# The Q projection of the next head moved into the attention loop, with a second QT buffer

### What does this kernel compute?

```python
h = rmsnorm(x, norm_mix_g[l])
proj = h @ w_in[l]
q, k, v, lru_u, lru_g = jnp.split(proj, [...], axis=-1)
attn_out = diff_attention(q.reshape(B, S, H, 2, d), k.reshape(B, S, H, 2, d),
                          v.reshape(B, S, H, V_HEAD_DIM), lam, subln_g[l], lambda_init)
...
# diff_attention, for one block of 128 queries
s = jnp.einsum('bhiqd,bhikd->bhiqk', qblk, kt).astype(jnp.float32)
s = jnp.where(dist >= 0, s - slopes * dist, -jnp.inf)
p = jax.nn.softmax(s, axis=-1)
p = p[:, :, 0] - lam * p[:, :, 1]
return jnp.einsum('bhqk,bhkd->bhqd', p.astype(v.dtype), vt)
...
mix = jnp.concatenate([attn_out, lru_out], axis=-1)
x = x + mix @ w_out[l]
x = x + jnp.square(jax.nn.relu(rmsnorm(x, norm_mlp_g[l]) @ w_up[l])) @ w_down[l]
return rmsnorm(x, final_g)
```

### Which lines change?

`QT` gets a second buffer. `q_proj` becomes the generator `q_tasks`, which gives control back after each of its four chunks of 512 queries. Inside the loop it is chained behind the V blocks of the next head and uses the same rotation of three banks; the call of `q_proj` behind `k_proj` at the end of a head goes. Both halves of a chunk are evicted by VectorE, where one was evicted by ScalarE. The first head's Q projection stays ahead of the loop.

```diff
--- before.py
+++ after.py
@@ -497,9 +497,9 @@
                 wqk_bb = [kb.buf("wqk")] * 2
                 KT = [sb("KT0", [128, 2, T], BF, sD)] * 2
                 KT_b = [kb.buf("KT")] * 2
-                QT = [sb("QT0", [128, 2, TO], BF, sD)] * 2
-                QT_b = [kb.buf("QT")] * 2
-                aug_d = [kb.dsem(f"aug{i}") for i in range(3)]
+                QT = [sb(f"QT{i}", [128, 2, TO], BF, sD) for i in range(2)]
+                QT_b = [kb.buf("QT") for _ in range(2)]
+                aug_d = [kb.dsem(f"aug{i}") for i in range(4)]
                 Vh2 = [sb(f"Vh{i}", [128, 32, 129], BF, sD) for i in range(2)]
                 V_b2 = [kb.buf("V") for _ in range(2)]
                 for i in range(2):
@@ -561,37 +561,47 @@
                         kb.op("dve", lambda e: e.tensor_copy(out=KT[s][0:64, 1, tsl], in_=pb[64:128, :]),
                               reads=[pbb], writes=[KT_b[s]])
 
-                def q_proj(h, nb):
+                def q_tasks(h, nb):
                     s = h % 2
                     w, wb = wqk_b[s], wqk_bb[s]
                     for m in range(2):
-                        kb.dma(QT[0][64:68, m, :], qaug[h], aug_d[2], writes=[QT_b[0]])
+                        kb.dma(QT[s][64:68, m, :], qaug[h], aug_d[2 + s], writes=[QT_b[s]])
                     for tc in range(4):
-                        pb, pbb = next_bank(0, nb)
+                        if nb == 1:
+                            pb, pbb = P[srot[0] % 3], Pb[srot[0] % 3]
+                            srot[0] += 1
+                        else:
+                            pb, pbb = next_bank(0, nb)
                         tsl = slice(tc * 512, (tc + 1) * 512)
                         for c in range(8):
                             kb.op("pe", lambda e, c=c: e.matmul(pb[:], lhsT=w[:, c, 0:128], rhs=hTo[:, c, tsl],
                                                                 start=(c == 0), stop=(c == 7)),
                                   reads=[wb, hTo_b], writes=[pbb], signal=(c == 7))
-                        kb.op("act", lambda e: e.activation(out=QT[0][0:64, 0, tsl], in_=pb[0:64, :], func=AF.Copy,
-                                                            scale=0.125),
-                              reads=[pbb], writes=[QT_b[0]])
-                        kb.op("dve", lambda e: e.tensor_scalar(out=QT[0][0:64, 1, tsl], in0=pb[64:128, :], scalar1=0.125,
+                        kb.op("dve", lambda e: e.tensor_scalar(out=QT[s][0:64, 0, tsl], in0=pb[0:64, :], scalar1=0.125,
                                                                scalar2=None, op0=ALU.mult),
-                              reads=[pbb], writes=[QT_b[0]])
+                              reads=[pbb], writes=[QT_b[s]])
+                        kb.op("dve", lambda e: e.tensor_scalar(out=QT[s][0:64, 1, tsl], in0=pb[64:128, :], scalar1=0.125,
+                                                               scalar2=None, op0=ALU.mult),
+                              reads=[pbb], writes=[QT_b[s]])
+                        yield
+
+                def chain(*gens):
+                    for g in gens:
+                        yield from g
 
                 load_wqk(0)
                 for _ in v_tasks(0, 3):
                     pass
                 k_proj(0, 3)
-                q_proj(0, 3)
+                for _ in q_tasks(0, 3):
+                    pass
                 for h in range(NH):
                     hs_ = h % 2
                     Vh, V_b = Vh2[hs_], V_b2[hs_]
                     nxt_tasks = None
                     if h + 1 < NH:
                         load_wqk(h + 1)
-                        nxt_tasks = v_tasks(h + 1, 1)
+                        nxt_tasks = chain(v_tasks(h + 1, 1), q_tasks(h + 1, 1))
                     tiles = [(I, m, kbk) for I in range(4) for m in range(2) for kbk in range(8 * I + 8)]
 
                     def geom(I, kbk):
@@ -719,7 +729,6 @@
                             for _ in nxt_tasks:
                                 pass
                             k_proj(h + 1, 3)
-                            q_proj(h + 1, 3)
                             if h + 1 == NH - 1:
                                 prefetch_x1()
                         if debug and h == 0 and I == 0:
```

### Where does the old version spend its time?

How to read it: one execution, slowest core, us unless ns; L and a number is a source line. 1 busy time by engine, 2 the same in 40 slices (tenths; PEclk the granted TensorE clock), 3 DMA queues, 4 the chain that set the end, 5 groups by cost and what they waited for, 6 DMA issues and landing times.

```text
span 1697.9 us, 24821 instructions; the slowest of 8 cores (1689.2 to 1697.9 us)
## 1 busy us (share of the span) xinstructions
PE 1195.7 (70%) x7776; PEld 647.5 (38%) x7776; DVE 867.3 (51%) x1563; ACT 662.0 (39%) x1135; POOL 435.9 (26%) x573
## 2 busy tenths in 40 slices
PE   1343344554267887788788889484999999999972
PEld 0011122222155664565466456231444444444431
DVE  2994666576633323332332331257556655664577
ACT  2441555554504673566357478021221122112221
POOL 1776666656611001000100000334311121211000
PEclk9855666666578998898899999697999999999986
DMA  5563000000020001001000330510413131310014
GB/s 168 198 245 102 1 0 1 1 1 0 1 59 20 1 2 40 2 1 22 19 2 2 92 110 2 153 46 20 154 50 100 50 99 51 100 50 26 1 50 148
DMA packets 53294, 93.02 MB, mean 55 GB/s; under 512 B 3568, under 2 KB 16112, under 8 KB 53136
## 3 DMA queue, kind: packets, MB, share of 16 engines
q1 hardware_dynamic: 53168, 91.43, 17.1%
HBM read 83.03 MB, written 8.39 MB: 54 GB/s over the span
## 4 chain that ended last, share of the span: by engine, by line
PE 57%; DVE 19%; issue 8%; POOL 6%; DMA 4%; ACT 4%; DVEq 1%; SPq 0%; POOLq 0%; ACTq 0%
PE P L874 13%; PE P L860 13%; PE P L644 8%; PE P L625 4%; PE P L540 4%; PE P L799 3%; PE P L556 3%; PE P L455 2%; DVE rtA L295 2%; PE P L573 2%; POOL uc L396 2%; DVE yb L839 1%; DMA xst<-xf 1%; DVE att L688 1%; PE P L620 1%
## 5 line engine op out<-in xcount | busy, mean ns | idle before, releaser
L635 ACT ACTIVATE pt<-P 128x512 bf16<-128x512 f32 (+3 forms) x640 | 304.2, 537 | 152.5 <-PE P L625 97.2
L644 PE MATMUL P<-Vh,pt 128*128 128x129 bf16 x2176 | 251.0, 230 | 10.9 <-DVE Osb L672 7.8
L860 PE MATMUL P<-hTo,wup_g 128*128 128x512 bf16 x1024 | 223.9, 381 | 12.9 <-POOL hTo L789 12.9
L863 ACT ACTIVATE sqm<-P 128x512 f32<-128x512 f32 x128 | 76.4, 597 | 365.4 <-PE P L860 348.1
L877 DVE TENSOR_TENSOR hT<-P,hT 128x512 f32<-128x512 f32 x256 | 177.0, 692 | 57.9 <-PE P L874 28.4
L644 PEld LDWEIGHTS P<-Vh,pt 128*128 128x128 bf16 x2176 | 166.0, 102 | 97.4 <-issue 64.6
L625 PE MATMUL P<-QT,KT 68*128 68x512 bf16 x384 | 155.6, 411 | 39.1 <-DVE Vh L543 38.4
L860 PEld LDWEIGHTS P<-hTo,wup_g 128*128 128x128 bf16 x1024 | 100.3, 98 | 135.7 <-issue 15.9
L701 POOL TENSOR_TENSOR sm<-sm,mhalf 128x4 f32<-128x4 f32 x16 | 16.1, 1009 | 476.0 <-DVE sm L696 476.0
L874 PE MATMUL P<-lru_mixT,wdn_g 128*128 128x512 bf16 x512 | 117.6, 393 | 24.7 <-DVE hT L877 17.9
L407 PE MATMUL P<-ucbf,wgate_b 128*128 128x512 bf16 x32 | 18.7, 586 | 156.1 <-POOL ucbf L404 144.4
(11 more groups left out here) (119 smaller groups left out, 1954.6 us busy)
## 6 DMA issues: line engine op xcount, KB each, us to landing
xst<-xf SPq DMA_DIRECT2D x8, 2048.0 KB, 10.0
wst<-wup SPq DMA_DIRECT2D x64, 256.0 KB, 3.3
wst<-wdn SPq DMA_DIRECT2D x64, 256.0 KB, 3.3
xst<-xo SPq DMA_DIRECT2D x4, 2048.0 KB, 8.3
hT<-xo SPq DMA_DIRECT2D x4, 2048.0 KB, 20.1
yT<-yb SPq DMA_DIRECT2D x8, 1024.0 KB, 4.5
wst<-wqkv SPq DMA_DIRECT2D x32, 192.0 KB, 3.4
wst<-wout SPq DMA_DIRECT2D x16, 256.0 KB, 3.8
```

The costliest lines, as they stand in the source:

```text
L635: kb.op("act", lambda e: e.activation(out=ptt[:, col0:512], in_=sps[:, col0:512], func=AF.Exp), reads=[spsb], writes=[pttb])
L644: kb.op("pe", lambda e, qi=qi, i=i: e.matmul(PO[qi][:, 0:129], lhsT=ptt[:, qi * 128:(qi + 1) * 128], rhs=Vh[:, kbk, :], start=(kbk == 0), ...
L860: kb.op("pe", lambda e, c=c: e.matmul(pb[:], lhsT=wup_g[s][:, c, j * 128:(j + 1) * 128], rhs=hmT[:, c, tsl], start=(c == 0), stop=(c == 7) ...
L863: kb.op("act", lambda e: e.activation(out=q[:], in_=pb[:], func=AF.Square), reads=[pbb], writes=[qb_])
```

### How fast was the old version?

| | |
|---|---|
| median time (3 runs, 1698.67 to 1698.94) | 1698.81 us |
| time of the profiled execution | 1699.38 us |
| its span, slowest of 8 cores | 1697.9 us (all cores 1689.2 to 1697.9) |
| TensorE matmul busy | 1195.7 us, 70% |
| VectorE busy | 867.3 us, 51% |
| ScalarE busy | 662.0 us, 39% |
| GpSimd busy | 435.9 us, 26% |
| chain that ended last, by engine | PE 57%, DVE 19%, issue 8%, POOL 6%, DMA 4%, ACT 4% |
| Q projection (L573) in that chain | 6.92 us for each of the four heads |

### What happened to the run time?

The kernel now needs 0.91% more time.

The changed kernel took 1716.68 us (median of 9 runs), the kernel before 1700.08 us beside it. The ratio is 1.0091, with a 95% interval of 1.0078 to 1.0104: slower by some 15.5 us. A few disturbed runs lie far above both and are left out of the ratio. The profiled execution's span is 1715.0 us on its slowest core (1703.0 to 1715.0).

A forecast was written before the change was run, and what follows sets the result against it. Taking the loop as bound by ScalarE (0.50 us a tile), it put 9.7 us against 6.9 saved: 2.8 us lost a head, 8.4 in three, plus 0.7; 1698.8 + 9.1 = 1707.9 us. Predicted 1707.5 us, 8 in 10 within 1701 to 1714.

The forecast's parts named there:

- The end of a head gives back 6.92 us of the projection.: End of a head, TensorE alone: the Q projection's 6.92 us leave the chain at three of four heads, 20.8 us.
- The loop has little idle TensorE time to give.: Loop where the tasks land: ScalarE sets 0.50 us a tile, TensorE needs 0.45 us a tile between scores.
- The first task's evictions queue behind VectorE's closing chain, and TensorE stops at the third tile behind it.: After group I = 2: VectorE's chain runs 602.56 to 611.9 us; TensorE stops at tile 103, before at tile 105.
- The three later tasks cost 5.9 us a head.: Loop, last three tasks: each with three tiles 3.1 us against 1.5, plus about 0.4 us bank wait; 5.9 us together.
- 0.4 us a task: Loop, later tasks: about 0.4 us where a score bank waits for 1.4 us of evictions.
- 9.7 forecast: Loop, cost for one head: 1.3 us resuming, 2.5 us for five tiles, 5.9 us for three tasks; 6.9 us saved.
- five tiles at 0.5 us, or 2.5: Loop after the stop: tiles 101 to 105 are still to do, 2.5 us a head.
- Beside that only 0.7 us, ahead of the first head.: Before the first head: the second VectorE eviction adds 0.7 us.
- A longer stop at a low clock could add some.: TensorE's stop in the loop: if longer and at a low clock, it could add some time; no size given.
- the forecast of +9 us: Whole kernel: 8.4 us lost in three heads plus 0.7 us, 1698.8 + 9.1 = 1707.9 us; slower 0.82.

### Why the forecast had the direction and not the size

The change moves the Q projection of the next head, 32 matmuls of 512 columns, from the end of a head into the attention loop. The main cause of the loss: the four tasks of eight matmuls found no idle time of TensorE to hide in where they land, the last group of a head's tiles (group 3), and the three rotating score banks add waits. The group took 47.7 us in place of 36.8, while the end of a head became only 7.2 us shorter: 10.9 - 7.2 = 3.8 us lost a head (rounded from 3.76), 11.3 us in three heads, of about 15.5 us measured (ratio 1.0091, interval 1.0078 to 1.0104). With the same code but the projection run behind K again, the kernel came back to 1.0009 (0.9993 to 1.0025) of the kernel before.

What the 10.9 us consist of was taken apart one piece at a time:

- **The stop behind VectorE's chain: 1.0 us net.** With the tasks begun at tile 113, after the chain and the transposes, the group took 46.7 us and the kernel 1.0064 (1.0041 to 1.0087).
- **The wait for a score bank: 2.4 us.** With the chunk also in the bank of the transposes, the group took 44.3 us and the kernel 1.0020 (1.0008 to 1.0032). A round of one task and three tiles fell from 4.0 to 3.56 us.
- **The tasks themselves: the remaining 7.5 us**, about what the end of a head gives back. Of these, 6.9 us are the 32 matmuls at the full clock, and the waits of a chunk for the evictions of the one before, 0.2 to 0.4 us each, come on top.

Whether finer pieces would be cheaper was not settled. With one matmul after every tile the group took 45.7 us, but TensorE then waited 1.2 us for the evictions at each of three chunks; with gaps between the chunks it took 45.4 us, but one wait had grown from 0.39 to 1.77 us, with a stretch at the low clock behind it. Compared at the same granted clock of 0.96, single matmuls took 43.4 us and eights 44.1. Less the longer waits, both runs of single matmuls would come to about 42 us (45.7 less 3.6, and 43.4 less 1.4; estimates), 2 us a head under the eights.

Point by point:

- *"The end of a head gives back 6.92 us of the projection."* Right: 6.3, 7.0 and 8.2 us at the three heads, 21.5 in all against 20.8 forecast.
- *"The loop has little idle TensorE time to give."* Right, and the reason for the outcome. Before, the starts of the score matmuls lay 0.49 us apart against 0.45 where TensorE sets the pace, some 2 us in the group's 48 tiles of full width (an estimate), for 6.9 us of matmuls.
- *"The first task's evictions queue behind VectorE's closing chain, and TensorE stops at the third tile behind it."* Right in every step: `attb` ended at about 618.1 us, the two evictions of 0.69 us followed, and the score tile started at 619.54 after a wait of 4.28 us. The Trainium skill states in "PSUM — Partial Sum Buffer", section "Engine vs sequencer instructions", that VectorE's queue is strict first in, first out and that matmuls start and complete in program order. The trace agrees: with its matmuls done by about 614.4 us, the bank was evicted only after the chain, and no later matmul passed the waiting one for 4.28 us. The wait was 5.94 us in 21 of 24 cases. This step weighed less than its length suggests, since TensorE had stopped here before too, for 3.8 us.
- *"The three later tasks cost 5.9 us a head."* This is the term that was mis-sized. From the second task to the third it took 5.4 us (620.02 to 625.45), from the third to the fourth 4.0 us, and the round behind the fourth another 4.0 us, where 3.5 had been reckoned for each and 1.5 is what three tiles take without a task. The second task ran at the low clock right after the stop and held TensorE for 3.1 us, not 1.73. The wait for the bank was put at 0.4 us a task; the waits shown on core 2 are 0.5 to 0.8 us, and late in the group a head took 2.4 us less with the chunk in another bank. The whole group came out at 10.9 us against 9.7 forecast, 3.7 us more in three heads.
- *What made this error look small.* From the end of `attb` to the scores of tile 113 the changed kernel took 15.4 us on core 2, where the terms of the forecast give 12.2. But the kernel before took 4.2 us there on core 1, where the forecast had put five tiles at 0.5 us, or 2.5: its first tiles behind the stop ran at the low clock too (0.54 granted in the first 3.7 us), at 0.86 us each. That 9.7 us came as near to 10.9 as it did is in part luck. The rows of the kernel before on core 1, VectorE's and then TensorE's (the last two starts show the pace of 0.49 us):

```profile
611.07 1.14 DVE L705 SCALAR_TENSOR_TENSOR attb<-att,sm,pv 128x128 bf16<-128x128 f32 x4 [1.25 <-POOL sm L701]
```

```profile
612.74 0.63 PE L625 MATMUL P<-QT,KT 68*128 68x512 bf16 x1
...
613.60 0.63 PE L625 MATMUL P<-QT,KT 68*128 68x512 bf16 x1
...
616.42 0.38 PE L625 MATMUL P<-QT,KT 68*128 68x512 bf16 x1
...
618.44 0.38 PE L625 MATMUL P<-QT,KT 68*128 68x512 bf16 x1
...
618.93 0.38 PE L625 MATMUL P<-QT,KT 68*128 68x512 bf16 x1
```

- *"Beside that only 0.7 us, ahead of the first head."* Ahead of the first head it was 1.1 us, and the other stretches of the attention stage, which the forecast put at nothing, add 3.7 us. Of these, 1.7 us are in the last head, which runs no tasks at all: on core 0, its first stretch after group 0 had about 9 us at a clock of 0.50 in the changed kernel and some 3 us at 0.55 in the kernel before. The kernel with the tasks begun at tile 113 shows both lengths in one execution, 20.1 us at a mean clock of 0.92 on core 0 and 22.4 us at 0.77 on core 1. The kernel with Q back behind K shows the same surplus in these other stretches (373.4 us, changed 373.9, before 369.2), so it does not come from the place of Q. What it does come from was not settled.
- *"A longer stop at a low clock could add some."* Only as far as which work falls under it: the time at the low clock in this group, worked out from the granted clock as twice (1 - clock) times the length, was 6.7 us on most cores both before and after.

So the forecast of +9 us missed two terms of about the same size, +3.7 us for the tasks and +4 us outside them, and the time lies above the range that ended at 1714.

The Trainium skill says in "Perfetto Trace Analysis", section "Optimization Strategy", that where the most-contended engine changes over a kernel's regimes, interleaving the regimes may improve performance. Here the trace bounds that: the regime of the projection is all TensorE, and the regime that it was mixed into had some 2 us of TensorE's time free in 36 us (the estimate above) apart from its one long wait, less than a third of what was moved in; in pieces of eight matmuls none of it was gained.

### What carries over to other kernels?

Before work is moved into a loop "to hide it", add up the idle time of the engine that does the work in the very stretch where it will land, and leave out waits that have another cause. Count it from the distances between starts, not from the busy time: here some 2 us of 36 were free (an estimate) for 6.9 us of matmuls. Then count the buffers that the moved work borrows: a chunk in a rotating score bank holds it until two evictions of 0.69 us are through, and they stand in line behind whatever VectorE was given before. Even the best of the shapes tried, late and in a bank of its own, only drew level with running the projection in one piece.

### What did the runs show of the hardware?

- With single matmuls in the loop and gaps between the chunks, a wait of 1.77 us on TensorE was followed on core 1 by 9.3 us with a granted clock of 0.58, 0.50 and 0.82 (full speed is 2.4 GHz, the low level 1.2). On core 2 the same wait at the same tile was followed by 4 us at 0.61 and 4 us at 0.96, about half as much time at the low level. The low clock behind a short wait can thus cost more than the wait (some 3.4 us on core 1, an estimate: half of the 6.9 us at the low level), and not the same on every core. The length of the wait alone does not tell: with tasks of eight begun at tile 113, a stop of 2.28 us on core 0 was followed by no low clock, the whole group standing at 1.00.
- The Trainium skill gives in "TensorE: Matmul & The Clock Gate", section "Wait — 56ns, not 53.3ns?", a spacing of 426.7 and 215.7 ns for back-to-back matmuls of 512 columns at the two levels. The traces agree: 32 of them took 6.92 us at the full clock (216 ns each), and in the second task of the changed kernel, at the low clock, the weight loads started 0.43 us apart:

```profile
621.01 0.15 PEld L577 LDWEIGHTS P<-hTo,wqk_b 128*128 128x128 bf16 x1 [0.27 <-issue]
621.43 0.15 PEld L577 LDWEIGHTS P<-hTo,wqk_b 128*128 128x128 bf16 x1 [0.28 <-issue]
621.86 0.15 PEld L577 LDWEIGHTS P<-hTo,wqk_b 128*128 128x128 bf16 x1 [0.28 <-issue]
```
